# Stage seams of a hybrid attention, Hyena and mixture-of-experts layer: another barrier, fewer semaphore clearings, earlier count reads

**Profiler page.** How to read it: one execution, slowest core, us unless ns; L and a number is a source line. 1 busy time by engine, 2 the same in 40 slices (tenths; PEclk the granted TensorE clock), 3 DMA queues, 4 the chain that set the end, 5 groups by cost and what they waited for, 6 DMA issues and landing times. The chain is left out here.

```text
span 2500.1 us, 42870 instructions
## 1 busy us (share of the span) xinstructions
PE 2243.6 (90%) x15061; PEld 1535.7 (61%) x15062; DVE 1340.5 (54%) x2309; ACT 1148.8 (46%) x2065; POOL 504.6 (20%) x842
## 2 busy tenths in 40 slices
PE   5998999999989997799999999669899999898996
PEld 2336777888756665366666666546566666556664
DVE  4556784233245554555555554347556756455763
ACT  4666221222234442644554454146556656455653
POOL 2771110000011100002222222321222122222111
PEclk8999999999989998899999999679999999999999
DMA  8993223223473533421222121649888997777993
GB/s 305 310 259 95 55 55 97 61 58 92 106 184 88 139 88 95 124 68 52 72 77 72 47 73 56 217 158 318 281 264 290 332 318 246 244 231 248 334 305 103
DMA packets 241312, 413.61 MB, mean 165 GB/s; under 512 B 25555, under 2 KB 128859, under 8 KB 236115
## 3 DMA queue, kind: packets, MB, share of 16 engines
q1 hardware_dynamic: 197248, 353.84, 43.2%
q0 software_dynamic: 18800, 44.71, 7.7%
q10 hardware_dynamic: 25125, 13.18, 1.9%
HBM read 344.44 MB, written 76.85 MB: 169 GB/s over the span
## 5 line engine op out<-in xcount | busy, mean ns | idle before, releaser
L936 PE MATMUL ps_proj<-sb_hTh,sb_winh 128*128 128x512 f32 x576 | 234.0, 406 | 5.1 <-DVE sb_hTl L1088 2.4
L2692 PE MATMUL ps_byp<-sb_w,sb_gT 128*128 128x512 f32 x512 | 232.8, 597 | 1.1 <-ACT sb_gT L2499 1.1
L938 PE MATMUL ps_proj<-sb_hTh,sb_winl 128*128 128x512 f32 x576 | 225.0, 391 | 0.0
L937 PE MATMUL ps_proj<-sb_hTl,sb_winh 128*128 128x512 f32 x576 | 224.7, 390 | 0.0
L2127 DVE CUSTOM_DVE_ANT_0 sb_lead<-ps_S,sb_mask 128x640 f32<-128x640 f32 x120 | 98.7, 822 | 118.4 <-PE ps_S L1944 118.0
L2692 PEld LDWEIGHTS ps_byp<-sb_w,sb_gT 128*128 128x128 f32 x512 | 92.1, 190 | 94.7 <-issue 91.8
L2040 ACT ACTIVATE sb_lead<-sb_lead,sb_nm 128x640 f32<-128x640 f32 x128 | 106.2, 830 | 84.7 <-DVE sb_nm L2131 84.0
L2034 ACT COPY sb_lead<-ps_PT 128x512 f32<-128x512 f32 x160 | 89.3, 580 | 89.7 <-PE ps_PT L1932 89.7
L936 PEld LDWEIGHTS ps_proj<-sb_hTh,sb_winh 128*128 128x128 f32 x576 | 108.6, 189 | 33.4 <-issue 4.1
L1061 ACT COPY sb_rope_or_conv<-ps_proj 128x512 f32<-128x512 f32 x48 | 28.3, 589 | 219.1 <-PE ps_proj L938 144.6
L937 PEld LDWEIGHTS ps_proj<-sb_hTl,sb_winh 128*128 128x128 f32 x576 | 108.7, 189 | 25.6 <-issue 4.1
(11 more groups left out here) (335 smaller groups left out, 5443.2 us busy)
## 6 DMA issues: line engine op xcount, KB each, us to landing
sb_lead<-in_exp_w SPq DMA_DIRECT2D x32, 2048.0 KB, 11.7
sb_w<-in_exp_w SPq DMA_DIRECT2D x32, 2048.0 KB, 9.0
sb_raw<-in_exp_w SPq DMA_DIRECT2D x32, 2048.0 KB, 12.1
sb_ada<-in_ada_w SPq DMA_DIRECT2D x16, 1536.0 KB, 7.7
scr_filt<-sb_fout SPq DMA_DIRECT2D x128, 128.0 KB, 3.3
sb_yh<-scr_filt SPq DMA_DIRECT2D x64, 256.0 KB, 5.1
scr_hy_in<-sb_hcT ACTq DMA_DIRECT2D x12, 1024.0 KB, 5.5
sb_win<-in_w_in SPq DMA_DIRECT2D x9, 1024.0 KB
```

The lines of the kernel that those rows point to most:

```text
L936: pe.matmul(mp[:, r % 4, 0:N], a, high[:, k, :], start=(k == 0), stop=False)
L937: pe.matmul(mp[:, r % 4, 0:N], a, low[:, k, :], start=False, stop=False)
L938: ins = pe.matmul(mp[:, r % 4, 0:N], b, high[:, k, :], start=False, stop=(k == KT - 1))
L2692: ins = pe.matmul(yp[:, part, :], gT[:, f, :], w2[par][:, f, part * 512:(part + 1) * 512], start=(f == 0), stop=(f == FT - 1), skip_group_ ...
```

**Old kernel.**

| what | before |
|---|---|
| median of three runs | 2511.38 us (2505.14 to 2511.58) |
| profiled execution, its own time | 2501.89 us |
| profiled execution, span | 2500.1 us |
| TensorE busy | 2243.6 us, 90% |
| VectorE busy | 1340.5 us, 54% |
| ScalarE busy | 1148.8 us, 46% |
| GpSimd busy | 504.6 us, 20% |
| mean granted TensorE clock | 0.962 |

**Task.**

```python
def trunk_layer(x, xc, mod_lat, mod_ctx, ...):
    sh1, sc1, g1, sh2, sc2, g2 = jnp.split(mod_lat[:, None, :], 6, axis=-1)
    h = modulate(rms_norm(x, norm1_w), sh1, sc1)
    proj = h @ w_in                                   # 1024 -> 2304
    ...
    att = windowed_attention(q, k, v, kc, vc, attn_sink)   # window 128, all context keys
    hy = hyena_mixer(proj[..., HY_OFF:], ...)              # two gated long convolutions by FFT
    mix = jnp.concatenate([rms_norm(att, ...), rms_norm(hy, ...)], axis=-1) @ w_out
    x = x + g1 * mix
    x = x + g2 * hierarchical_moe(modulate(rms_norm(x, norm2_w), sh2, sc2), ...)
    ...
# hierarchical_moe: 4 groups of 8 experts; every token goes to 2 experts of one group;
# each expert is (silu(x @ w1) * (x @ w3)) @ w2 with w1, w3: 1024 x 512, w2: 512 x 1024
```

**Change tried.** The five blocks are opened with `no_gpsimd_drain=True`. A stage takes an argument `clear`: stages 4 and 6 clear the semaphores gathered so far and then pass a barrier with `sem_only=True`; stages 12, 3 and 5 clear nothing and have no barrier beyond that of their block. In stage6 SyncE reads the counts of experts 0 and 1 before it waits for `blank` and `g.last_records`, instead of after; for the later experts the counts are read where they were.

```diff
-    def stage(self):
+    def stage(self, clear):
 
         @contextmanager
         def scope():
             with ExitStack() as st:
                 yield st
-            self.nc.clear_and_free_semaphores(list(self.sems.values()))
-            self.nc.all_engine_barrier()
-            self.sems = {}
+            if clear:
+                self.nc.clear_and_free_semaphores(list(self.sems.values()))
+                self.nc.all_engine_barrier(sem_only=True)
+                self.sems = {}
         return scope()
...
-    with e.stage() as st:
+    with e.stage(clear=False) as st:
...
-        block = st.enter_context(nc.Block())
+        block = st.enter_context(nc.Block(no_gpsimd_drain=True))
...
-            def records(ex):
-                many, lots = span(sp, ex)
+            def records(ex, many, lots):
                 with sp.If(many > 1):
...
+            first, second = span(sp, 0), span(sp, 1)
             sp.wait_ge(blank, 1)
             sp.wait_ge(g.last_records, 32)
             sp.sem_inc(passed_s, 1)
             sp.sem_inc(rl, 16)
             sp.sem_inc(lhm, 1)
-            records(0)
-            records(1)
+            records(0, *first)
+            records(1, *second)
...
             def next_weights(ex, par):
-                records(ex + 2)
+                records(ex + 2, *span(sp, ex + 2))
```

More of the change, by code:

```diff
@@ L1208, in stage4 @@
     nth = [sum(x == uses[n] for x in uses[:n + 1]) for n in range(len(uses))]
-    with e.stage() as st:
+    with e.stage(clear=True) as st:
         fwd, yh = g.fwd, g.yh
```

**Effect.** The edit saved 0.63% of the run time.

| | before | after |
|---|---|---|
| median, same chip | 2511.38 us (2505.14 to 2513.89) | 2492.12 us (2491.17 to 2500.55) |
| profiled execution, its own time | 2501.89 us | 2492.07 us |
| profiled execution, span | 2500.1 us | 2490.3 us |
| mean granted TensorE clock | 0.962 | 0.962 |

The ratio of after to before is 0.9937, 95% interval 0.9921 to 0.9953: 15.8 us less, 11.8 to 19.8 (the two medians alone differ by 19.3).

What follows compares the result with a forecast made beforehand. Each stage ends in a barrier every engine must reach, so the whole program pays for seams. Gains of 4.7 + 1.8 + 0.4 + 4 = 10.9 us were summed; predicted 2499 us, range 2489 to 2508.

Steps and rivals of the forecast that it cites:

- That time saved at the seam into stage6 reaches the end: From the seam into stage6 on, work was said to run unbroken to the end, so time saved there shortens the program.
- the chain that ended last: The sequence of dependent work finishing last, said to run without a break from the seam into stage6 to the end.
- The seam into stage6: Between stage5 and stage6: of GpSimd's 6.4 us gap about 5 us put down to the drain; gain 4.7 us.
- The seams into stages 3 and 4: At these two stage starts clearing and second barrier fall away: an estimated 0.9 us of 1.5 us gained at each.
- The seam into stage5: At the start of stage5 clearing and second barrier stay, but the barrier is lighter: gain 0.4 us.
- The tail: From the last scatter's landing near 2493.8 us to the span's end at 2500.1: of 6.3 us the drain may be 4.
- The doubt: At the program's end, the 4 us saved by dropping the drain may come back as the program's own ending.
- Stage6 in another order: In stage6 earlier weight loads delay record loads twice more, and the end drain saves nothing: about 2518 us; slower chance 0.06.

**Why the prediction was right, and which terms were off.**

The main cause of the measured outcome is the drain of GpSimd's queue at the ends of the last two blocks, stage5 (attention and routing) and stage6 (the experts). In the trace of the kernel before it is an instruction of 7.12 us at the end of stage5 and of 5.87 us at the end of stage6, and all engines wait for it. With the drain put back in all five blocks, and the rest of the change kept, the kernel took 2504.87 us, 0.9985 of the time before; with the drain alone taken out of the kernel before, 0.9958; with the whole change 0.9937 and, in a second comparison, 0.9949.

The forecast was 2499 us, with a sum of 10.9 us for the gain; the sum alone gives 2500.5, and no term stands for the other 1.5 us. Measured was 2492.12, 15.8 us less by the ratio (11.8 to 19.8). What the traces show at the seams into stages 3, 4, 5 and 6 and at the end, as means of two profiles of each kernel, is 0.72 + 0.70 - 0.69 + 4.90 + 5.61 = 11.2 us. That lies within the second comparison (12.8 us, 9.3 to 16.3) and just under the interval of the first. That the forecast sum is so near to 11.2 is in part luck: a tail taken 1.6 us too small made up for 0.4 us too much at two seams and 1.1 us at a third. Point by point:

- **That time saved at the seam into stage6 reaches the end.** It was read from the chain that ended last, which in the trace of the kernel before begins only at 1642.11 us, with the first gather of stage6, behind the seam. It held all the same: with the old code stage6 took 841.3 and 841.9 us when its first record load came 10.56 and 11.64 us behind the last scatter into the table, and 841.3 when it came 8.44 us behind.
- **The seam into stage6, forecast 4.7 us, about 5 us of drain.** Held. The first record load went from 11.1 to 6.5 us behind the last scatter into the table (means of two profiles each), and TensorE's first instruction by 4.9 us. The reasoning held too: the scatter's landing became the wait that ends last, and the counts are read inside that wait. With the drain alone taken out of the kernel before, and so without the early reads, the load came at 8.44 us; 1.4 us of the difference are the reads and 0.5 a later landing in that execution. With the drain in place the reads gave nothing.
- **The seams into stages 3 and 4, forecast 0.9 us each.** A little too high: 0.7 each, from 1.48 to 0.77. With the drain alone removed they stayed at 1.5, so this part is the left-out clearing and second barrier.
- **The seam into stage5, forecast 0.4 us of gain.** The wrong side: it grew from 1.22 to 1.90 us, in every profile with the new clearing, drained or not, and stayed at 1.28 with the old clearings. The step that failed was to price the lighter barrier and to forget that this clearing now takes in the semaphores of three stages instead of one. The trace shows the price: GpSimd's clearing there is two instructions of 0.31 us, each with a short drain of its own ahead of it, 1.0 us in all, where it was one of 0.17 us and 0.3 us in all.
- **The tail, forecast 4 us with the doubt that it might come back in the program's ending.** Too small: from 13.30 to 7.69 us behind the start of the last scatter into the output, 5.6. The forecast took that scatter's landing as 7.1 us, from scatters of another kind; its own took 6.0 to 6.4. Putting the drain back in the last block alone brought the tail to 13.99, with a drain instruction of 6.03 us, and the ratio to 0.9978. The doubt was unfounded.
- **Stage6 in another order, as the way to a slower kernel.** It did not come, though some of the gain may have been given back: the stretch from TensorE's first instruction in stage6 to the last scatter took 841.3 to 841.9 us in the three profiles with the old code around the drain and 842.5 to 845.9 in the five with the new one. Two profiles of the changed kernel gave 845.2 and 845.9, some 4 us more than before. No run isolated this, and why it is so stays open. The 2518 us put on that way does not follow from its terms either: without the 4 us of the tail, and with 10.33 us twice, it is 2525.

The 10.4 us between the two profiled spans of the changed kernel, and 9.6 between those of the kernel before, are the reason that one profile of each could have misled: in the first pair stage5 seemed 5.4 us shorter after the change. In the repeat of the changed kernel TensorE's matmuls of stage5 took 5.0 us more of busy time at a granted clock of 0.95 instead of 0.96. The granted clock moves between its two levels (1.2 and 2.4 GHz) within the stage: from 45 to 54 us into stage5 it was 1.00 in the first profile of the changed kernel and 0.50 to 0.51 in the repeat. The Trainium skill's page "TensorE: Matmul & The Clock Gate", section "What's actually happening", says of a kernel's start that the number and the length of the matmuls at the lower clock vary from run to run; these profiles agree inside stage5, with the 5.0 us for the same 3,200 matmuls.

**What to carry to other kernels.**

Look at what GpSimd did last before a barrier: a drain that is still running when the others are already waiting is paid by all (here some 5 to 6 us), one that is over before they arrive is free, so removing it pays only at the former seams. The drain is an instruction in the trace, with a start and a length, so its price can be read there before anything is changed. When a barrier is removed, look for the wait that ends last in its place and move into it whatever must come behind it, here the count reads, which gave 1.4 us without the drain and nothing with it. Compare seams by distances between instructions in several profiles, not whole spans, when spans of one kernel differ by as much as the change is worth.

**What the runs showed of the hardware.**

- The drain has a price of its own with nothing left to wait for. At the end of the program GpSimd waits for all its scatters before the block ends; the drain behind that wait took 5.87 us in three profiles, to the nanosecond alike, and 6.03 in a fourth. At the end of stage3, behind a wait for GpSimd's plain stores, it took 3.50 us. Where vector work came last it ended with that work: 0.5 us behind it in stage12, 0.1 in stage4. What it spends the time on behind transfers, no run shows.
- With the last scatter still under way, at the end of stage5, the drain ended 1.4 us behind the scatter's landing in all four profiles that have it, though the landing came 4.8 to 5.9 us behind the scatter's start. So there it ends with the transfer and not after a set time.
- Without the drain a barrier does not mean that GpSimd is done: VectorE began stage6 at 1622.69 us, GpSimd's last scatter of stage5 at 1622.84. The Trainium skill's page "PSUM — Partial Sum Buffer", section "Engine vs sequencer instructions", says that a sequencer waits only until earlier instructions are dispatched, while a drain waits until the engine is idle; the trace agrees, with VectorE's start 0.15 us ahead of the scatter's without the drain and 7.25 us behind it with the drain put back in stage5 alone. What is safe then rests on semaphores that the transfers themselves raise, as the 2.9 us wait at line 2604 for the scatter's landing shows.
- Gathering clearings does not make them free: the clearing instructions behind stage4 took 0.62 us for three stages together, against 0.71 for the three apart in the kernel before, and they now stand in one seam, which took 1.9 us against 1.2.
